# A hybrid attention block on eight cores: the order of the query block and of the index products

## The diff under test

In the query block the squares of tiles 2 and 3 come ahead of the first product, and from then on "C" of tile s stands before product s - 4 (s - 2 before); a product's transpose follows it three products later instead of two. For this `tok` has four tiles instead of three. The staging tiles of the nope queries, `qst`, are four instead of two, each with its own semaphore; an unused tile is dropped. In the key block the positions of the index products are rounded so that they come in twos: two "Z", then the two "W" of the pair before.

```diff
-            qst = [spaceW.take(BF16, 512) for _ in range(2)]
-            rst = spaceW.take(BF16, 4, 128)
+            qst = [spaceW.take(BF16, 512) for _ in range(4)]
...
-            order = [("F", 1)]
-            for s in range(NQ):
-                order += [("C", s)] + ([("TC", s - 1)] if s else [])
-                if s >= 2:
-                    order += [("P", 1, s - 2)] + ([("TP", 1, s - 4)] if s >= 4 else [])
-            order += [("TC", 7), ("F", 2), ("P", 1, 6), ("TP", 1, 4), ("FB",), ("F16",), ("P", 1, 7), ("TP", 1, 5)]
+            order = [("F", 1), ("C", 0), ("C", 1), ("TC", 0), ("C", 2), ("TC", 1), ("C", 3), ("TC", 2)]
+            for s in range(4, NQ):
+                order += [("C", s), ("P", 1, s - 4), ("TC", s - 1)] + ([("TP", 1, s - 6)] if s >= 6 else [])
+            order += [("P", 1, 4), ("TC", 7), ("TP", 1, 2), ("F", 2), ("P", 1, 5), ("TP", 1, 3), ("FB",), ("F16",), ("P", 1, 6), ("TP", 1, 4), ("P", 1, 7), ("TP", 1, 5)]
...
-                tok = [space1.take(BF16, 512) for _ in range(3)]
+                tok = [space1.take(BF16, 512) for _ in range(4)]
...
-                            sp.dma_start(out=Qn_scr[:, h, half * 512:half * 512 + 512], in_=qst[qn_n[e] % 2]).then_inc(st_qn[qn_n[e] % 2].up(16), 16)
+                            sp.dma_start(out=Qn_scr[:, h, half * 512:half * 512 + 512], in_=qst[qn_n[e] % 4]).then_inc(st_qn[qn_n[e] % 4].up(16), 16)
...
-                            if j >= 3:
-                                w.wait_ge(t_full, turn["TP", PS[j - 3][1], PS[j - 3][2]] + 1)
-                            act.activation(out=heads(tok[j % 3], H)[:, :, cols:hd], in_=pv[:, :, cols:hd], func=AF.Copy, scale=stq[:, s, 3:4])
+                            if j >= 4:
+                                w.wait_ge(t_full, turn["TP", PS[j - 4][1], PS[j - 4][2]] + 1)
+                            act.activation(out=heads(tok[j % 4], H)[:, :, cols:hd], in_=pv[:, :, cols:hd], func=AF.Copy, scale=stq[:, s, 3:4])
...
-                            if k >= 2:
-                                w.wait_ge(st_qn[k % 2], 16 * (k // 2))
-                            act.activation(out=qst[k % 2], in_=bank(e)[:], func=AF.Copy).then_inc(p_ev.up(), 1)
+                            if k >= 4:
+                                w.wait_ge(st_qn[k % 4], 16 * (k // 4))
+                            act.activation(out=qst[k % 4], in_=bank(e)[:], func=AF.Copy).then_inc(p_ev.up(), 1)
...
-            zpos += [lo + (START[s] - lo) * (i + 0.7) / n for i in range(n)]
+            zpos += [lo + (START[s] - lo) * (i - i % 2 + 1.2) / n for i in range(n)]
```

More of the change, by code:

```diff
@@ L412, in build_program @@
                 (w16_in, wqb_in, p_full, p_ev, x_sq, x_var, x_rs, k_sq, k_var, k_rs, k_n, r_mul, r_add, t_full, t_ev, folded, st_tp0, st_tp1, st_tp2, st_tp3,
-                 st_qr, st_qn0, st_qn1, xn_in0, xn_in1) = sems(
+                 st_qr, st_qn0, st_qn1, st_qn2, st_qn3, xn_in0, xn_in1) = sems(
                     "w16_in", "wqb_in", "p_full", "p_ev", "x_sq", "x_var", "x_rs", "k_sq", "k_var", "k_rs", "k_n", "r_mul", "r_add", "t_full", "t_ev", "folded",
-                    "st_tp0", "st_tp1", "st_tp2", "st_tp3", "st_qr", "st_qn0", "st_qn1", "xn_in0", "xn_in1")
-                xn_in, st_tp, st_qn = (xn_in0, xn_in1), (st_tp0, st_tp1, st_tp2, st_tp3), (st_qn0, st_qn1)
+                    "st_tp0", "st_tp1", "st_tp2", "st_tp3", "st_qr", "st_qn0", "st_qn1", "st_qn2", "st_qn3", "xn_in0", "xn_in1")
+                xn_in, st_tp, st_qn = (xn_in0, xn_in1), (st_tp0, st_tp1, st_tp2, st_tp3), (st_qn0, st_qn1, st_qn2, st_qn3)
                 halves = [(t, i) for t in range(8) for i in range(2)]
@@ L447, in _ @@
                             w.wait_ge(p_ev, done(e))
-                            sp.dma_start(out=Qn_scr[:, h, half * 512:half * 512 + 512], in_=qst[qn_n[e] % 2]).then_inc(st_qn[qn_n[e] % 2].up(16), 16)
+                            sp.dma_start(out=Qn_scr[:, h, half * 512:half * 512 + 512], in_=qst[qn_n[e] % 4]).then_inc(st_qn[qn_n[e] % 4].up(16), 16)
                     for b in range(4):
                         w.wait_ge(st_tp[b], 128)
-                    for b in range(2):
-                        w.wait_ge(st_qn[b], 128)
+                        w.wait_ge(st_qn[b], 64)
                     w.wait_ge(st_qr, 16)
@@ L501, in _ @@
                             H, hd, half = (8, 64, 8) if b <= 2 else (4, 128, 16)
-                            rope(e, heads(tok[p_n[e] % 3], H), H, half, s, 2 * half)
+                            rope(e, heads(tok[p_n[e] % 4], H), H, half, s, 2 * half)
                             if s == 7 and b in (1, 2):
@@ L666, in _ @@
                                 w.wait_ge(r_add, rope_n["P", e[1], s] + 1)
-                                from_ = tok[p_n["P", e[1], s] % 3]
+                                from_ = tok[p_n["P", e[1], s] % 4]
                             else:
```

## What the kernel has to compute

```python
h = rmsnorm(x, g_mix[l])
c_q, c_kv, k_rope, q_d, k_d, v_d, q_idx, k_idx, w_idx = jnp.split(h @ w_in[l], offsets, axis=-1)
# mixer A (latent attention)
q = (rmsnorm(c_q, g_cq) @ w_qb).reshape(b, s, MLA_HEADS, MLA_NOPE + MLA_ROPE)
q_nope = q[..., :MLA_NOPE]
q_rope = rope(q[..., MLA_NOPE:], pos, MLA_ROPE)
# mixer B (indexer, per block of 128 queries)
logits = jax.nn.relu(jnp.einsum('bqhd,bkd->bqhk', qib, k_idx).astype(jnp.float32) * (IDX_DIM ** -0.5))
score = jnp.einsum('bqhk,bqh->bqk', logits, wb.astype(jnp.float32))
allowed = key_chunk[None, :] <= qc[:, None]
score = jnp.where(allowed[None], score, -jnp.inf)
_, sel = lax.top_k(score, n_sel)
```

## Baseline

| | before |
|---|---|
| median of 3 runs | 2952.11 us |
| profiled execution | 2959.77 us |
| its span, slowest core | 2958.2 us (cores 2932.2 to 2958.2) |
| TensorE busy | 2551.0 us (86%) |
| VectorE busy | 1435.0 us (49%) |
| ScalarE busy | 1075.0 us (36%) |
| GpSimd busy | 570.0 us (19%) |

### Profiler output for the unedited kernel

How to read it: one execution, slowest core, us unless ns; L and a number is a source line. 1 busy time by engine, 2 the same in 40 slices (tenths; PEclk the granted TensorE clock), 3 DMA queues, 4 the chain that set the end, 5 groups by cost and what they waited for, 6 DMA issues and landing times. The chain is left out here.

```text
span 2958.2 us, 44036 instructions; the slowest of 8 cores (2932.2 to 2958.2 us)
## 1 busy us (share of the span) xinstructions
PE 2551.0 (86%) x14616; PEld 1245.6 (42%) x14880; DVE 1435.0 (49%) x2565; ACT 1075.0 (36%) x1577; POOL 570.0 (19%) x1556
## 2 busy tenths in 40 slices
PE   3485759999989897967899889977999999999998
PEld 1141324343333333435666665433444444444443
DVE  4130316656666666864554674362433533524425
ACT  1322336666556563214444883122211121121122
POOL 0361666544333321220000000010000000000000
PEclk8797979999999998989999999989999999999999
DMA  9588755554544322433012955121744444444433
GB/s 212 86 129 163 150 116 120 116 109 89 93 96 82 84 45 45 82 84 102 1 30 94 174 142 151 21 34 24 114 86 70 73 86 73 70 86 76 68 57 128
DMA packets 191931, 270.82 MB, mean 92 GB/s; under 512 B 54112, under 2 KB 153696, under 8 KB 185056
## 3 DMA queue, kind: packets, MB, share of 16 engines
q0 software_dynamic: 86096, 145.07, 31.2%
q1 hardware_dynamic: 105616, 122.92, 15.2%
HBM read 374.69 MB, written 38.34 MB: 140 GB/s over the span
## 5 line engine op out<-in xcount | busy, mean ns | idle before, releaser
L1692 DVE TENSOR_TENSOR x<-pw,x 128x512 f32<-128x512 f32 x544 | 373.3, 691 | 609.2 <-PE pw L1765 508.1
L1079 PE MATMUL pm<-wk,QdT 128*128 128x512 bf16 x1997 | 491.8, 392 | 3.0 <-issue 0.4
L1821 PE MATMUL pq<-OT,regM 128*128 128x512 bf16 x2009 | 446.1, 381 | 9.8 <-ACT regM L1665 5.2
L1765 PE MATMUL pw<-regM,QdT 128*128 128x512 bf16 x2006 | 442.1, 379 | 2.2
L1014 DVE TENSOR_SCALAR_CACHE_REDUCE OT<-OT,bis 128x2048 uint8<-128x2048 f32 (+3 forms) x216 | 390.9, 1810 | 17.9 <-DVE OT L1014 0.5
L1261 ACT ACTIVATE P<-pS 128x1024 bf16<-128x1024 f32 (+7 forms) x352 | 285.0, 830 | 169.5 <-PE pS L1401 144.6
L945 ACT ACTIVATE regM<-pz 128x1024 bf16<-128x1024 f32 x288 | 288.2, 1025 | 125.9 <-PE pz L1107 125.9
L1671 ACT ACTIVATE pq<-pq 128x512 f32<-128x512 f32 x128 | 74.5, 582 | 683.9 <-PE pq L1821 683.9
L1079 PEld LDWEIGHTS pm<-wk,QdT 128*128 128x128 bf16 x2048 | 204.6, 101 | 247.0 <-issue 27.6
L1821 PEld LDWEIGHTS pq<-OT,regM 128*128 128x128 bf16 x2048 | 200.3, 98 | 251.9 <-issue 13.2
L1765 PEld LDWEIGHTS pw<-regM,QdT 128*128 128x128 bf16 x2048 | 200.7, 98 | 241.4
(11 more groups left out here) (232 smaller groups left out, 2645.2 us busy)
## 6 DMA issues: line engine op xcount, KB each, us to landing
m<-x_all SPq DMA_DIRECT2D x64, 512.0 KB, 4.9
QdT<-xT POOLq DMA_DIRECT2D x64, 512.0 KB, 6.7
regM<-w_up POOLq DMA_DIRECT2D x16, 2048.0 KB, 16.0
regM<-w_down POOLq DMA_DIRECT2D x16, 2048.0 KB, 12.9
Vd_scr<-regM SPq DMA_DIRECT2D x16, 516.0 KB, 9.9
V<-Vd_scr SPq DMA_DIRECT2D x8, 1032.0 KB, 7.6
wk<-xq SPq DMA_DIRECT2D x8, 1024.0 KB, 27.3
wk<-wk_side POOLq DMA_DIRECT2D x2, 4096.0 KB, 55.9
```

Of the source, the lines that this page charges most:

```text
L1079: op = pe.matmul(pm[u % 2][:], lhsT=xB[t % 2][:, c, :], rhs=wk[:, c, 384 + 512 * i:896 + 512 * i], start=c == 0, stop=c == 15)
L1692: dve.tensor_tensor(out=xs_, in0=pw[k % 4][:], in1=xs_, op=ALU.add).then_inc(added.up(), 1)
L1765: op = pe.matmul(o_, lhsT=aT[ch % 2][:, fb, qs], rhs=wd[ch % 2][:, fb, g * 512:(g + 1) * 512], start=4 * i + fb == 0, stop=4 * i + fb == n ...
L1821: op = pe.matmul(pq[:, b * 512:b * 512 + 512], lhsT=wu[ch % 2][:, c, fb * 128:(fb + 1) * 128], rhs=hT[:, c, half * 512:half * 512 + 512], ...
```

## Timing with the edit

Change in run time: -3.8%.

The changed kernel takes 2839.84 us (median of 4 runs, 2832.27 to 2948.5) beside 2950.7 us before (median of 4 runs). In one run of each kernel some cores were granted a lower clock and took longer, and the ratio leaves these two runs out. It is 0.9619, 95% interval 0.9592 to 0.9645: 112.4 us faster, give or take 8.

The account below looks back on a forecast made before the run. Where the change acts, TensorE should bound the kernel but waits for others. Savings of 33 us (query block), 16 us (Qn staging) and 9 us (key block) sum to 58 us, so 2894 us, 8 times in 10 between 2868 and 2924.

Parts of the forecast that it names:

- The key block: Key block: index products in twos hide most of 27.5 us of score-bank copy waits; 9 us net saved.
- the waits for the copy of the score bank: Key block: a unit's first index product waits 27.5 us in sum for ScalarE's copy; twos hide most of it.
- The losses that I set against them: Key block: two relus at once asked of ScalarE, and 28.6 us of mask waits growing if TensorE arrives earlier.
- The squares further ahead: Query block: squares two slots earlier remove five 6 us waits and some 7 us of slow products; 33 us saved.
- Two small terms: Query block: some 7 us from slow products after the waits; a few microseconds staying at the start and where the chain just fits.
- The loads behind: Blocks behind the first products: start that much earlier, as their loads are issued at the end of these products.
- The four staging tiles: Qn products: three store rounds of some 9 us instead of seven, evictions ending near 241 instead of 257.27; 16 us saved.
- The strongest other way: Loads collide with stores, VectorE's search absorbs the pairs' gain, relus cost 27 us per key block; 20 us query gain, 2959 us.

## Review

### Why the prediction was wrong, and where it was right

**The key block is the step that failed, and it is half of the gain.** I counted 9 us net for doing the index products in twos: 27.5 us of waits that go, less what would come back. Alone they gave 57.5 us (ratio 0.9805), and in the whole change the key block took 896 us instead of 952 (mean of eight cores). Two things were mis-sized.

First, a cost that I had put at nothing because I had not seen it. The index products are matmuls over 64 rows, two of them side by side (the two together add 0.22 us), and all others around them are over 128 rows. Going from one kind to the other costs TensorE about 0.1 us each way: eight key matmuls take 1.82 us from start to start ahead of an index product and 1.72 us ahead of other 128-row matmuls, and one index product takes 0.32 us where a second one behind it adds 0.22. Before, there were 287 such groups, in twos there are 144. The proof is the kernel with the twos in place and only the second index product of each pair moved behind the two sums of its slot, which has 287 groups again: the same matmuls in the same slots, none of the waits for the copy, and 25 of the 57.5 us were lost, about 0.18 us a group. TensorE's idle time did not grow with it (84 us in the key block of core 5 beside 90); its busy time did, by 28.7 us. Other weights and another bank alone are not the cost: a single sum between other 128-row matmuls takes 0.43 us and two together 0.87. Whether it lies in the 64 rows or in two matmuls standing side by side was not separated. The costs were readable in the timeline before the change, from start to start; a row's duration (0.39 us for both matmuls) hides them, as it is not what the product costs the stream.

The Trainium skill, page "TensorEngine Tiling (Array Packing)", section "Tiling Modes", says that changing the tiling mode drains TensorE. The traces fit that, with 0.1 us each way; they show the cost of the change, and not what the array does in it.

Second, the waits for the copy of the score bank. That they would go was right: 26.7 us in 16 waits on core 5 became none. The losses that I set against them hardly came. I feared that VectorE's threshold search would absorb what TensorE wins; TensorE's two waits for masks went only from 24.7 and 15.1 us to 30.2 and 15.3. Two relus at once cost ScalarE no more than before (279.4 us for all 288 relus, 288.2 before), and the wait of index products for a relu went only from 7.7 to 9.6 us. And the clock gave something back: after a copy wait of 2.59 us, the next eight key matmuls took 3.04 us instead of 1.89, at a granted clock of 0.61 between 816.15 and 819.13 us (2.4 GHz would be 1.00, 1.2 GHz 0.50); it was 1.00 in the 8 us before the wait, and 1.00 again from 819.13 us on. The clock fell so behind eight of the ten longest copy waits on that core (2.2 to 2.8 us each), and behind six of ten on core 5. The kernel with the second index product behind the sums has the copy waits away and the number of groups kept, and was 32.5 us faster than before. On core 5 its key block was 34.9 us shorter: TensorE's idle time fell by 22.9 us (26.7 us of copy waits, less 3.2 us more for masks and a little else), and its busy time by 12.0 us with the same matmuls and as many groups. The granted clock in the block rose from 0.94 to 0.95; a rise by 0.01 of 946 us would be 9 us (an estimate, both being rounded). That the 12 us are the clock is worked out, not tested by itself.

This is the row pair of the kernel before that shows both the wait and the slower clock behind it:

```profile
815.73 0.63 PE L1118 MATMUL psc<-regM 128*128 128x512 bf16 x1 [2.59 <-ACT OT L952]
816.15 3.04 PE L1079 MATMUL pm<-wk,QdT 128*128 128x512 bf16 x8
```

**The squares further ahead: right in mechanism, a little low.** Each of the first products waits for the normalised square of a later tile; I said that with these squares made two products earlier five waits of 6 us and the slow products behind them would go, 33 us net. The new order alone, with its fourth tile for the products' output, gave 39.2 us (ratio 0.9867); in the traces of before and after, the stretch shrank by 41.6 us, from 78.74 to 37.14 us. Two small terms were mis-sized. I counted 7 us for the slow products behind the five waits, but they took 28.3 us where five at 3.62 us take 18.1, so 10 us; with the 30 us of waits that is 40. And I had taken a few microseconds off for a chain that would only just fit. It fits: from the second product on, no wait is left in the stretch, and each takes 3.62 us. The loads behind moved with it, as forecast: with the new order alone the key block started 42 us earlier (mean of eight cores).

**The four staging tiles: right total, by luck, from a misread row and a missed loss.** I forecast that four staging tiles in place of two would end the evictions of the nope queries (Qn) 16 us earlier, and alone they gave 15.6 us (ratio 0.9947). But the row that I took for the last of the Qn evictions, at 257.27 us, was the twelfth of 16; they ended at 273.5, so they lasted 63 us and not 47. With four tiles they take 32 to 33 us, 30 us less on ScalarE, about twice what I counted. About half of that is lost behind them, which I had not counted: on the mean of eight cores the last eviction came 28 us earlier with four tiles alone, the square of x behind it 21 us, the key block 15 us. The first of these losses is seen. ScalarE then squares tiles of x, whose loads are issued after the last Qn store, into DMA that is still full of the weight loads; such a load took 16.3 us from issue to landing after the change and 6.3 before, and ScalarE's wait rose from 5.73 us to 12.77 us with the four tiles alone and 14.97 us with the whole change. The second loss stays open. That the stores were held by latency and not by bandwidth was right: the median from issue to landing was 7.6 us with two in flight and 7.7 us with the four tiles alone, 8.0 us in the whole change, in stretches with a DMA share of 1.07 and more.

**The strongest other way** (stores colliding with loads, VectorE's search setting the end, new relu waits) did not come about: stores took 8.0 us instead of 7.6, the mask waits grew by under 6 us and the relu waits by 2 us.

The main cause of the measured 112.4 us, then: 57.5 us from index products in twos (25 us of it fewer switches between 64-row and 128-row matmuls, the other 32.5 us the copy waits and, as worked out above, the clock behind them), 39.2 us from the order of the query block, 15.6 us from the staging tiles. The three, each run alone, add up to the whole: 112.3 us, each known to within some 5 us.

### What to carry to other kernels

Count the changes between matmuls of different row tiling, not only the matmuls: read the stream from start to start, with and without a neighbour of the other kind, and group the small ones as far as their banks allow. When a wait hangs between two engines in a chain of every round, try moving the feeding step two rounds ahead: here it removed five waits of 6 us and 10 us of slow products behind them. A gain on an engine off the end of the chain is worth only what the next wait on that engine leaves of it, so read the rows past the stretch, to its real end.

### What was not expected of the hardware

- A group of 64-row matmuls among 128-row ones costs TensorE about 0.2 us beyond its own matmuls: 1.61 us a slot with two groups, 1.41 us with one, and 25 us over the key block for 143 groups (0.18 us each).
- A store of 128 KB took 7.6 us (median) from issue to landing in a stretch of full DMA with two in flight, and 7.7 to 8.0 us with four.
- After a wait of 2.59 us, eight matmuls took 3.04 us instead of 1.89, at a granted clock of 0.61: a wait can cost something behind it too, though not each did.
